# Hybrid decoder step on eight cores: other steps for the new tokens' loads, the staged items and the merge

### Which function is being tuned?

```python
for g in range(3):                       # (window, dilation) = (128,1), (512,4), (2048,16)
    # prompt: 128 strided keys for each query
    s = q @ k.T * 128**-0.5 + bias_g     # masked
    m = max(s); p = exp(s - m); den = sum(p)
    o_g = p @ v / den; lse_g = m + log(den)
    # sample: the same for one new token against the cache, whose last row is the new key and value
att = sum_g softmax_g(lse_g) * o_g       # the three groups are merged by their statistics
```

### What does the change do?

Only steps and the waits that go with them change. `LOAD_AT`, `NEW_AT` and `SUM_AT` give the steps of the sample tokens' loads, products and sums for n = 0 to 11; the first head's items go from steps 16, 17, 18, 19 to 10, 12, 14, 16, those of the other heads from 3, 6, 9, 12 to 4, 6, 9, 12; the spread, the gather, both merges and the exponential between them come a step earlier for the first three heads; the last head's first merge follows its spread directly. ScalarE's copy of smA waits for the factors of the head before, and a wait of kc0 and kc1 becomes that for the item before in the buffer. A weight load goes from step 24 to 20.

```diff
@@ -414,7 +414,9 @@
         return (("q", "k")[i % 2], i % 4 // 2, h, i // 4)
 
     LEAD = 6
-    NEW_AT = [20 * h + (21 if h == 0 else 10) + 3 * g for h in range(4) for g in range(3)]
+    LOAD_AT = [13, 15, 23] + [20 * h + x for h in (1, 2, 3) for x in (8, 10, 14)]
+    NEW_AT = [20, 21, 27] + [20 * h + x for h in (1, 2, 3) for x in (12, 14, 18)]
+    SUM_AT = [22, 23, 28] + [20 * h + x for h in (1, 2, 3) for x in (13, 15, 19)]
     EXTRA = [[] for _ in range(NIT)]
     for t in range(16):
         EXTRA[t // 2] += [("k2", t)]
@@ -425,7 +427,7 @@
     EXTRA[16] += [("smV", 2)]
     for h in range(4):
         for i, it in enumerate((("smA", h), ("smQ", h), ("kc1", h), ("kc0", h))):
-            EXTRA[20 * h + (16 + i if h == 0 else 3 + 3 * i)].append(it)
+            EXTRA[20 * h + ((10, 12, 14, 16) if h == 0 else (4, 6, 9, 12))[i]].append(it)
     FIRST = []
     for t in range(16):
         FIRST.append(("v", 0, t))
@@ -887,6 +889,8 @@
         for s in range(NIT):
             if s == 80:
                 pe_gather(3)
+            if s in (23, 43, 63):
+                pe_weights(s // 20 - 1)
             h, x_ = value_step(s)
             if h == 3 and x_ < 16:
                 pe_turn(h, x_)
@@ -910,10 +914,10 @@
                     pe_turn_k2(TURN_AFTER[it])
             if s in EARLY:
                 pe_ret_gemm(*EARLY[s])
-            if s in (20, 40, 60):
-                pe_gather(s // 20 - 1)
-            if s % 20 == 2 and 20 < s < 100:
-                pe_weights(s // 20 - 1)
+            if s in (19, 39, 59):
+                pe_gather(s // 20)
+            if s == 82:
+                pe_weights(3)
         for i in range(-1, NCH):
             c = SEQ[i] if i >= 0 else None
             n = SEQ[i + 1] if i + 1 < NCH else None
@@ -1110,6 +1114,8 @@
         elif kind in ("smV", "smK", "smA", "smQ"):
             w = 128 if kind == "smQ" else 512
             act.wait_ge(*at("g", *it))
+            if kind == "smA" and it[1]:
+                act.wait_ge(*at("w", it[1] - 1))
             p = KV_PREV[it]
             if p and (p[0] == "k2" or p[:2] == ("v", 2)):
                 act.wait_ge(*at("ev", *p))
@@ -1196,7 +1202,7 @@
         act_probs(0)
         act_probs(1)
         for s in range(NIT):
-            if s % 20 == 2 and 20 < s < 100:
+            if s in (21, 41, 61, 82):
                 h = s // 20 - 1
                 act.wait_ge(*at("dd", h))
                 A.activation(out=ee, in_=dd, func=AF.Exp).then_inc(*act_cmb("ee", h))
@@ -1377,8 +1383,10 @@
                 dve.wait_ge(*at("ev", *p))
             w = 512
         elif it[0] in ("kc0", "kc1"):
-            dve.wait_ge(*at("ev", "v", 2, 15))
             dve.wait_ge(*at("g", *it))
+            p = KV_PREV[it]
+            if p and (p[0] == "k2" or p[:2] == ("v", 2)):
+                dve.wait_ge(*at("ev", *p))
             w = 512 if it[0] == "kc1" else 128
         else:
             return
@@ -1532,8 +1540,10 @@
         dve_scores(0)
         dve_scores(1)
         for s in range(NIT):
-            if s % 20 == 0 and 0 < s < 100:
-                dve_spread(s // 20 - 1)
+            if s in (19, 39, 59, 80):
+                dve_spread((s + 1) // 20 - 1)
+            if s == 80:
+                dve_merge1(3)
             if s == 82:
                 dve_merge2(3)
             if s % 20 == 3 and 20 < s < 100:
@@ -1553,9 +1563,9 @@
             h, x_ = value_step(s - 1)
             if h is not None and x_ >= 4 and x_ % 4 == 0:
                 dve_att(h, x_ // 4 - 1)
-            if s % 20 == 1 and 20 < s < 100:
+            if s in (20, 40, 60):
                 dve_merge1(s // 20 - 1)
-            if s in (22, 42, 62):
+            if s in (21, 41, 61):
                 dve_merge2(s // 20 - 1)
             if s == 93:
                 dve.wait_ge(*at("smp_t"))
@@ -1574,7 +1584,7 @@
                 c, j = ROPE[s]
                 dve_ret_rope(c, c, j)
             for n in range(12):
-                if s == NEW_AT[n] + 2:
+                if s == SUM_AT[n]:
                     dve_new_scores(n)
         for k in range(4):
             dve.wait_ge(*at("kvo", *kv_last[k]))
@@ -1855,7 +1865,7 @@
             for it in EXTRA[s]:
                 if it[0] == "k2" or it[:2] == ("v", 2):
                     pool_cast(it)
-            if s == 24:
+            if s == 20:
                 pool.wait_ge(*at("g", "kc0", 0))
                 load_head(2)
             if s == 35:
@@ -2061,7 +2071,7 @@
                     if s % 20 == i and s // 20 < 3:
                         sp_bias(g, s // 20 + 1)
             for n in range(12):
-                if s == NEW_AT[n] - 4:
+                if s == LOAD_AT[n]:
                     sp_new_first(n)
             if s == 79:
                 sp_new_values(0)
```

### What did one profiled run look like?

How to read it: one execution, slowest core, us unless ns; L and a number is a source line. 1 busy time by engine, 2 the same in 40 slices (tenths; PEclk the granted TensorE clock), 3 DMA queues, 4 the chain that set the end, 5 groups by cost and what they waited for, 6 DMA issues and landing times.

```text
span 1536.6 us, 26456 instructions; the slowest of 8 cores (1518.1 to 1536.6 us)
## 1 busy us (share of the span) xinstructions
PE 1440.9 (94%) x8919; PEld 773.3 (50%) x8919; DVE 823.4 (54%) x1585; ACT 593.1 (39%) x1293; POOL 278.4 (18%) x339
## 2 busy tenths in 40 slices
PE   5999988898789999998999989999999999999997
PEld 3445554565555544444555544554454454454443
DVE  2124435766663555554344436546656656656776
ACT  4554334545435456665222224431121121121565
POOL 2111214253313335553000001100000000000111
PEclk9999998999879999998999999999999999999999
DMA  9542243422362225104421044559999999940112
GB/s 223 129 104 83 90 86 72 81 41 50 92 142 69 64 51 118 36 25 120 93 55 29 1 92 129 107 101 171 148 163 178 160 162 175 170 122 19 65 74 83
DMA packets 51386, 152.67 MB, mean 99 GB/s; under 512 B 5620, under 2 KB 27001, under 8 KB 46136
## 3 DMA queue, kind: packets, MB, share of 16 engines
q0 software_dynamic: 8352, 43.52, 18.2%
q10 hardware_dynamic: 1540, 44.00, 14.6%
q1 hardware_dynamic: 41364, 63.47, 14.1%
HBM read 173.67 MB, written 64.81 MB: 155 GB/s over the span
## 4 chain that ended last, share of the span: by engine, by line
PE 83%; DMA 5%; DVE 4%; issue 3%; ACT 2%; POOL 1%; SPq 1%; DVEq 0%; ACTq 0%; POOLq 0%
PE psum L286 75%; DMA smk<-ks 3%; DMA xt<-x 1%; DMA xr<-x 1%; PE psum L641 1%; PE psum L698 1%; ACT x2T L1311 1%; PE psum L839 1%; PE psum L667 1%; DMA kp<-kvst 1%; PE psum L732 1%; PE psum L772 1%; ACT jk L1301 0%; PE psum L814 0%; PE psum L994 0%
## 5 line engine op out<-in xcount | busy, mean ns | idle before, releaser
L286 PE MATMUL psum<-wm,rT 128*128 128x512 bf16 (+1 forms) x1088 | 240.9, 381 | 0.1
L286 PE MATMUL psum<-h2T,wm 128*128 128x411 bf16 (+1 forms) x1280 | 224.3, 337 | 1.1 <-ACT h2T L1267 1.1
L1688 DVE TENSOR_TENSOR xb<-psum,xb 128x512 f32<-128x512 f32 (+1 forms) x272 | 185.7, 690 | 44.9 <-DVE xb L1688 24.3
L1290 ACT ACTIVATE rl<-psum 128x411 f32<-128x411 f32 (+1 forms) x160 | 81.9, 512 | 317.6 <-PE psum L286 317.5
L286 PE MATMUL psum<-wr,hT 128*128 128x512 bf16 x768 | 186.0, 390 | 0.8 <-DVE rt L1754 0.8
L286 PEld LDWEIGHTS psum<-h2T,wm 128*128 128x128 bf16 x1280 | 123.9, 97 | 101.0 <-issue 3.7
L286 PEld LDWEIGHTS psum<-wm,rT 128*128 128x128 bf16 (+1 forms) x1088 | 104.6, 97 | 127.4 <-issue 5.5
L1697 DVE TENSOR_TENSOR rT<-psum,rl 128x411 bf16<-128x411 f32 (+1 forms) x160 | 93.7, 586 | 132.3 <-ACT rl L1290 132.3
L286 PE MATMUL psum<-hT,wqk 128*128 128x512 bf16 x640 | 154.8, 388 | 0.0
L286 PE MATMUL psum<-hT,t1w 128*128 128x411 bf16 (+1 forms) x640 | 120.5, 342 | 0.0
L286 PEld LDWEIGHTS psum<-wr,hT 128*128 128x128 bf16 x768 | 72.7, 101 | 80.0 <-issue 8.8
(11 more groups left out here) (225 smaller groups left out, 1987.0 us busy)
## 6 DMA issues: line engine op xcount, KB each, us to landing
ks<-ck ACTq DMA_DIRECT2D x16, 1023.5 KB, 34.7
vs<-cv ACTq DMA_DIRECT2D x16, 1023.5 KB, 29.2
wm<-w_up POOLq DMA_DIRECT2D x8, 1024.0 KB, 36.5
wm<-w_dn POOLq DMA_DIRECT2D x8, 1024.0 KB, 28.1
y<-xb SPq DMA_DIRECT2D x16, 512.0 KB, 2.6
kt<-rk SPq DMA_DIRECT2D x17, 432.0 KB, 3.4
xr<-x SPq DMA_DIRECT2D x14, 512.0 KB, 3.8
wr<-w_ret POOLq DMA_DIRECT2D x6, 1024.0 KB, 14.5
```

Of the source, the lines that this page charges most:

```text
L286: ins = T.matmul(out, lhsT=l, rhs=r, start=(i == 0), stop=(i == n - 1))
L1290: A.activation(out=rl[nu % 4][:, 0:w], in_=ps[:, nu % 4, 0:w], func=AF.Relu).then_inc(*act_up("rl", j, fi, bi))
L1688: V.tensor_tensor(out=xv, in0=ps[0:rows, bank_of["dn", j, t, hf], :], in1=xv, op=ALU.add).then_inc(*dve_dn("dadd", j, t, hf))
```

### What were the times without the change?

| | before |
|---|---|
| time, median of 3 runs | 1545.86 us (1544.09 to 1726.61) |
| profiled execution, own time | 1538.11 us |
| its span, slowest core | 1536.6 us (cores 1518.1 to 1536.6) |
| TensorE busy | 1440.9 us, 94% of the span |
| VectorE, ScalarE, GpSimd busy | 54%, 39%, 18% |
| chain that ended last, TensorE | 83% |
| chain that ended last, smk<-ks transfers | 3% |

### What was expected?

TensorE, busy 94% of the span, was taken to set the time, except for waits in attention. Terms 6.9 + 7 + 5 - 2 - 3 + 3 gave about 17 us gained: 1529 us, 1517 to 1543 in 8 of 10 cases.

### Did it help?

Run time went down by 1.3%.

The changed kernel takes 1525.47 us in the median, against 1545.92 us before: a ratio of 0.987, with a 95% interval of 0.9854 to 0.9885. It is faster by 20 us, which is within 2%. The profiled execution took 1524.23 us. In most kernels here some executions ran slower on one or both dies (1726.61 us of the kernel before, 1567.0 us of the changed one); the medians hold them, the ratios and their intervals leave them out, and so differences between kernels are taken from the ratios, as shares of 1545 us.

What follows compares the result with a forecast made beforehand.

Steps and rivals of the forecast that it cites:

- The step that failed: First head's merge at 220 us: its last staged item is stored three steps earlier, so all 6.9 us of waiting goes.
- GpSimd's waits: Attention, 205 to 460 us: TensorE's 11.3 us of waits for GpSimd's scaling, held up by late key rows, shrink by 7 us.
- Its reason why the first head's key row was late: First head's loads stood behind the second head's stores; the change issues them before or right after earlier sums.
- Factors: After the merge in attention: factors merged one step earlier, fetched at the same place, remove 5 of 6.9 us of waiting.
- New waits in steps 10 to 16: Second values' stores alternate with the staged items on staging buffer 0 there, costing 3 us.
- The rival outcome: Steps 10 to 16: four buffer 0 handovers each hold TensorE 5.45 us, 22 in all; about 1551 us; no separate chance.
- The last head: Fourth head: its last load is issued a step later, giving about 2 us back.
- The clock: From 220 to 262 us: less TensorE idling keeps its clock up, gaining about 3 us.

### Why was the prediction right in its time, though not in every step?

The forecast was 1529 us, with 1517 to 1543 as its range and a small gain within 2%; 1525.5 us was measured, a gain of 20 us where 17 was forecast. The sum was near, but it was made of terms that missed in opposite directions.

**The main cause of the gain** is that TensorE no longer waits in attention for the factors after the merge (6.9 us on the slowest core before, none after) and hardly for GpSimd's scaling (11.3 us before, 0.3 after), while its wait for the spread statistics grew (8.3 us to 14.5). The net of the three is 11.7 us, against 13.4 us by which the slowest core's span shrank.

Undoing the parts shows what each is worth. With the first head's staged items earlier and the later heads' first item (smA) a step later, and nothing else, the kernel of before fell from 1544 to about 1529 us (two runs), and the wait at the first head's gather was gone; the later heads' smA alone gave about 6 us of that. Putting the merges back in the changed kernel cost 7 us, with a wait of 6.1 to 6.7 us for the factors. With the weight load out of the way, putting the sample steps back cost about 9 us, with waits of 1.4 to 10.5 us for GpSimd. That is 15 + 7 + 9 = 31 us, and the changed kernel with its weight load at the old step is in fact 33 us below the kernel before (ratio 0.9784). Moving the weight load took 13 us of it back (ratios 0.987 and 0.9784), which leaves the 20 us measured. The parts do not simply add: with the weight load at its new step, putting the sample steps back cost nothing (1524.24 us): the waits for GpSimd came back, and the first head's last store took 8.9 to 11.8 us in place of 13.4 to 15.0.

**The step that failed: "The change stores that item three steps earlier, so I take all 6.9 us as gone."** The wait at the first head's gather did not go, it grew from 3.4 to 7.2 us by core to 9.3 to 10.9. The prediction listed what the change does to the stores and passed over its one line on the third head's weights, loaded from step 20 and no longer from 24. That load is 1.3 MB. It was issued 0.6 us ahead of the 64 KB store on which the statistics wait, and both landed within 0.3 us of each other: the store took 13.4 to 15.0 us. With this line alone undone it took at most 5.34 us, the wait at the first gather was 2.1 us at most, and the kernel took 1510.59 us. The change thus left 13 us on the table, and that the forecast came out near the measurement is in part luck: a gain of 33 us was cut down to 20 by a line that it did not price. It also took 5.45 us for the last store of the first head; that is the 256 KB store before it, and the last one took 3.40 us.

The Trainium skill, DMA: Bandwidth & Descriptors, section Issuing engines are not separate DMA queues, says that transfers issued by different engines run on the same 16 DMA engines and interleave. The trace agrees: SyncE's store took 14.74 us beside GpSimd's weight load and 4.18 us without it. The section Queues, rings and completion order adds that each DMA engine goes round the queues that have work and takes a whole packet from one before it switches. Here, in the 20 us of the collision, the weights' queue moved 144 packets with 1.31 MB, about 9 KB each, and the store's queue 1669 with 1.25 MB, under 1 KB each. That the difference in packet size sets the store's time was not isolated.

**GpSimd's waits, 7 of 11.3 us taken as gone.** The prediction says that GpSimd stands at a product of the sample tokens until its key row has landed. That was right, and the size too small: 0.3 us was left on the slowest core, 3.8 at worst. Its reason why the first head's key row was late, four stores ahead of it on SyncE's queue, was at most part of it: with the row issued ahead of those stores, it still took 17.84 us on the slowest core. In both cases the third head's weights were on their way. On the slowest core before, the four key rows issued near a weight load reached their product after 10.3 to 11.7 us, the six others after 3.3 to 5.9. In the changed kernel the rows near a weight load took 8.4 to 17.0 us over all cores, and TensorE yet waited 3.8 us at most: the change did not make these loads short. Its products stand at later steps of a head, so less of that head's scaling is left behind them in GpSimd's order. The weights' new step freed the first head's third key row (at most 6.7 us, where it had been 7.9 to 10.6, and 7.0 to 12.5 on the four cores that waited for it with the weight load alone put back), and hit the store instead.

These waits differed most by core, 3.5 to 11.3 us, and the three cores with the largest, 6.9 to 11.3, were the three slowest. So the spans drew together, from 1518.1 to 1536.6 us before to 1513.5 to 1523.2 after; the slowest core gained 13.4 us, the die medians 7.7 and 11.3.

**Factors, 5 of 6.9 us taken as gone.** All of it went.

**New waits in steps 10 to 16, 3 us.** They do not show: from 150 to 216 us, which holds these steps, TensorE's list of waits is empty on all eight cores. The rival outcome, four handovers of a staging buffer at 5.45 us each, did not show in TensorE's waits.

**The last head, 2 us back for a load issued a step later.** The load is issued two steps later, from 74 and not 72. The wait at that head's gather grew from 1.4 or 1.8 us by core to 2.2 to 3.8, and fell to 1.4 or 1.8 again with the old sample steps. So the direction was right and the size at most 2.4 us.

**The clock, 3 us gained at 220 to 262 us.** Half right. On the slowest cores the granted clock went from 0.83 to 1.00 of 2.4 GHz at 250 to 262 us, but stayed at 0.77 at 220 to 235, where TensorE still stood. It was 1.00 there in the kernel whose weight load was moved away. How much time this was worth was not measured by itself; TensorE's busy time fell by 2.4 us.

### What carries over to other kernels?

When a store or a load is on the chain, look at everything that is in flight during it on any queue, and move large weight loads away from it; here moving one by four steps was worth 13 us. Look for a new neighbour at its new place too: at its old step this load delayed a key row, at the new one a store. Judge every line of a rescheduling, also the one that seems a side matter; here it took back 13 of 33 us. And when undoing one part changes nothing, read its waits before calling it idle: two opposite effects may hide in an unchanged time.

### What did the runs show of the hardware?

A 64 KB store, the first head's kc0, took 2.4 to 5.5 us in the kernel before and 3.2 to 5.3 us with the weight load alone put back, both with no weight load in flight. With a 1.3 MB load of another queue issued 0.6 us before it, it took 13.4 to 15.0 us behind sample loads on its own queue, and 8.9 to 11.8 us without them. In both kernels it landed within 0.3 us of the weight load on every core, although it had a queue of its own. Without the weight load the sample loads held it far less: they were present when it took 4.18 us.

The key rows of the sample tokens, 2 KB each, show the same. The second one reached its product after 8.4 to 10.8 us with the weight load issued 1.8 us behind it, and after 4.3 to 7.6 us with the weight load moved by four steps.
